# Short groups of the conv projections placed between the long ones, and the last token chunk finished in four pieces

### What is the reference?

```python
b_gate, c_gate, h_in, g_conv = ...          # columns of x @ w_in, 1536 wide each
u = c_gate * h_in
y = sum(w[j] * up[:, j:j + T] for j in range(3)) + b   # up: two earlier inputs, then u
o_conv = b_gate * y                          # then times silu(g_conv)
...
h = einsum('btd,de->bte', m, w_o)
x_new = layernorm(2**0.25 * x + h)           # 2048 wide, weights ln_g, ln_b
```

### What was edited?

In the conv stage the groups of the 64 tokens are built first, get working buffers of their own (cgs, bgs, scs, tbs), and one of the four is put behind the gate group of each block of 512. In the last chunk of 64 tokens the row is handled in four pieces of 512: (r - mean) * ln_g, then * rstd + ln_b; pieces 0 and 1 get their second step on ScalarE and GpSimd, 2 and 3 on VectorE, and each piece has a store of its own. rstd and nmr also get dependency records apart from those of the statistics.

```diff
-        for tb, (t0, tn) in enumerate(TBLK):
+        late = []
+        for tb in (4, 0, 1, 2, 3):
+            t0, tn = TBLK[tb]
+            if tb < 4:
+                k = ci[0] % 2
+                ci[0] += 1
+                cg, bg, sc, tbf = (conv[n][k] for n in ("cg", "bg", "sc", "tb"))
...
+            else:
+                cg, bg, sc, tbf = (conv[n] for n in ("cgs", "bgs", "scs", "tbs"))
...
-            out += group(cmm(1, tb), tn, ev_c)
-            out += group(cmm(2, tb), tn, ev_h)
-            out += group(cmm(0, tb), tn, ev_b)
-            out += group(cmm(3, tb), tn, ev_g)
+            gs = [group(cmm(1, tb), tn, ev_c), group(cmm(2, tb), tn, ev_h), group(cmm(0, tb), tn, ev_b), group(cmm(3, tb), tn, ev_g)]
+            if tb == 4:
+                late = gs
+            else:
+                out += gs[0] + gs[1] + gs[2] + gs[3] + late[tb]
...
+        if tc == 16:
+            def center(db):
+                w = slice(db * 512, (db + 1) * 512)
+                S.add(DVE, STT(rr_[s][0:tn, w], rr_[s][0:tn, w], mv[s][0:tn, 0:1], lng[0:tn, w], ALU.subtract, ALU.mult),
+                      reads=[r_last[db], r_stat[s], r_lg], writes=[r_last[db]])
+
+            def scale(eng, db):
+                w = slice(db * 512, (db + 1) * 512)
+                if eng == DVE:
+                    S.add(DVE, STT(rr_[s][0:tn, w], rr_[s][0:tn, w], rstd[s][0:tn, 0:1], lnb[0:tn, w], ALU.mult, ALU.add),
+                          reads=[r_last[db], r_rstd[s], r_lb], writes=[r_last[db]])
+                else:
+                    S.add(ACT, ACTF(rr_[s][0:tn, w], rr_[s][0:tn, w], AF.Copy, scale=rstd[s][0:tn, 0:1]),
+                          reads=[r_last[db], r_rstd[s]], writes=[r_last[db]])
+                    S.add(POOL, TT(rr_[s][0:tn, w], rr_[s][0:tn, w], lnb[0:tn, w], ALU.add),
+                          reads=[r_last[db], r_lb], writes=[r_last[db]])
+                S.add(SP, DMA(O["y_s"][:, w], rr_[s][0:tn, w]), reads=[r_last[db]], dmasem=d_yl[db])
+            S.add(ACT, ACTF(rstd[s][0:tn, :], mv[s][0:tn, 1:2], AF.Sqrt, bias=epsb[0:tn, 0:1]),
+                  reads=[r_stat[s], r_one], writes=[r_rstd[s]])
+            center(0)
+            S.add(DVE, lambda e: e.reciprocal(out=rstd[s][0:tn, :], in_=rstd[s][0:tn, :]),
+                  reads=[r_rstd[s]], writes=[r_rstd[s]])
+            scale(POOL, 0)
+            center(1)
+            scale(POOL, 1)
+            center(2)
+            scale(DVE, 2)
+            center(3)
+            scale(DVE, 3)
+            break
```

More of the change, by code:

```diff
@@ L858, in build @@
     r_u0 = Res("u0")
+    r_cgs, r_bgs, r_scs, r_tbs = Res("cgs"), Res("bgs"), Res("scs"), Res("tbs")
     r_us = Res("us")
@@ L870, in conv_buffers @@
         conv["sx"] = b("sx", [128, 512], F32, [r_sx])
+        for n, rr in (("cgs", r_cgs), ("bgs", r_bgs), ("scs", r_scs), ("tbs", r_tbs)):
+            conv[n] = b(n, [128, NS], F32, [rr])
         up = conv["up"]
@@ L886, in cmm, with ev_c, ev_h @@
             return mm
-        for tb, (t0, tn) in enumerate(TBLK):
-            st = {}
-            def ev_c(bk, tb=tb, tn=tn, st=st):
-                st["k"] = ci[0] % 2
-                ci[0] += 1
[L893 to L897, removed]
+        late = []
[3 more added lines that the diff above has]
+                k = ci[0] % 2
+                ci[0] += 1
+                cg, bg, sc, tbf = (conv[n][k] for n in ("cg", "bg", "sc", "tb"))
+                rcg, rbg, rsc, rtb = r_cg[k], r_bg[k], r_sc[k], r_tb[k]
+            else:
+                cg, bg, sc, tbf = (conv[n] for n in ("cgs", "bgs", "scs", "tbs"))
+                rcg, rbg, rsc, rtb = r_cgs, r_bgs, r_scs, r_tbs
+            def ev_c(bk, tn=tn, cg=cg, rcg=rcg):
+                S.add(ACT, COPY(cg[:, 0:tn], banks[bk][:, 0:tn]), reads=[bankr[bk]], writes=[rcg])
+            def ev_h(bk, tb=tb, t0=t0, tn=tn, cg=cg, bg=bg, sc=sc, tbf=tbf, rcg=rcg, rbg=rbg, rsc=rsc, rtb=rtb):
                 if tb < 4:
-                    S.add(DVE, TT(conv["up"][:, 2 + t0:2 + t0 + tn], banks[bk][:, 0:tn], conv["cg"][k][:, 0:tn], ALU.mult),
-                          reads=[bankr[bk], r_cg[k]], writes=[r_u[tb]])
+                    S.add(DVE, TT(conv["up"][:, 2 + t0:2 + t0 + tn], banks[bk][:, 0:tn], cg[:, 0:tn], ALU.mult),
+                          reads=[bankr[bk], rcg], writes=[r_u[tb]])
                     ub, o, rr = conv["up"], t0, [r_u[tb], r_u[tb - 1] if tb else r_u0]
@@ L903, in ev_h @@
                     S.add(POOL, COPY(conv["us"][:, 0:2], sconvT[:, :, c]), reads=[r_late], writes=[r_us])
-                    S.add(DVE, TT(conv["us"][:, 2:2 + tn], banks[bk][:, 0:tn], conv["cg"][k][:, 0:tn], ALU.mult),
-                          reads=[bankr[bk], r_cg[k]], writes=[r_us])
+                    S.add(DVE, TT(conv["us"][:, 2:2 + tn], banks[bk][:, 0:tn], cg[:, 0:tn], ALU.mult),
+                          reads=[bankr[bk], rcg], writes=[r_us])
                     ub, o, rr = conv["us"], 0, [r_us]
-                tbf = conv["tb"][k]
                 S.add(DVE, TS(tbf[:, 0:tn], ub[:, o + 2:o + 2 + tn], cwT[:, 2, c:c + 1], ALU.mult, cbT[:, c:c + 1], ALU.add),
-                      reads=rr + [r_late], writes=[r_tb[k]])
+                      reads=rr + [r_late], writes=[rtb])
                 for j in (1, 0):
                     S.add(DVE, STT(tbf[:, 0:tn], ub[:, o + j:o + j + tn], cwT[:, j, c:c + 1], tbf[:, 0:tn], ALU.mult, ALU.add),
-                          reads=rr + [r_late, r_tb[k]], writes=[r_tb[k]])
+                          reads=rr + [r_late, rtb], writes=[rtb])
                 if tb == 3:
@@ L916, in ev_h, with ev_b @@
                     S.add(POOL, COPY(ustail[:, :, c], conv["us"][:, NS:NS + 2]), reads=[r_us], writes=[r_ut])
[L918 to L926, removed]
+            def ev_b(bk, tn=tn, cg=cg, bg=bg, sc=sc, tbf=tbf, rcg=rcg, rbg=rbg, rsc=rsc, rtb=rtb):
+                S.add(ACT, COPY(bg[:, 0:tn], banks[bk][:, 0:tn]), reads=[bankr[bk]], writes=[rbg])
+                S.add(POOL, TT(tbf[:, 0:tn], tbf[:, 0:tn], bg[:, 0:tn], ALU.mult),
+                      reads=[rtb, rbg], writes=[rtb])
@@ L927, in ev_g @@
+            def ev_g(bk, tb=tb, t0=t0, tn=tn, cg=cg, bg=bg, sc=sc, tbf=tbf, rcg=rcg, rbg=rbg, rsc=rsc, rtb=rtb):
                 if tabled:
-                    S.add(ACT, ACTF(sc[:, 0:tn], banks[bk][:, 0:tn], AF.Silu), reads=[bankr[bk]], writes=[r_sc[k]])
+                    S.add(ACT, ACTF(sc[:, 0:tn], banks[bk][:, 0:tn], AF.Silu), reads=[bankr[bk]], writes=[rsc])
                 else:
                     sx = conv["sx"]
-                    S.add(ACT, ACTF(sc[:, 0:tn], banks[bk][:, 0:tn], AF.Exp, scale=-1.0), reads=[bankr[bk]], writes=[r_sc[k]])
+                    S.add(ACT, ACTF(sc[:, 0:tn], banks[bk][:, 0:tn], AF.Exp, scale=-1.0), reads=[bankr[bk]], writes=[rsc])
@@ L932, in ev_g @@
                     S.add(DVE, COPY(sx[:, 0:tn], banks[bk][:, 0:tn]), reads=[bankr[bk]], writes=[r_sx, bankr[bk]])
[L933 to L937, removed]
@@ L938, in conv_pieces @@
-            out += group(cmm(1, tb), tn, ev_c)
-            out += group(cmm(2, tb), tn, ev_h)
-            out += group(cmm(0, tb), tn, ev_b)
-            out += group(cmm(3, tb), tn, ev_g)
+                    S.add(ACT, ACTF(sc[:, 0:tn], sc[:, 0:tn], AF.Ln, bias=1.0), reads=[rsc], writes=[rsc])
+                    S.add(ACT, ACTF(sc[:, 0:tn], sc[:, 0:tn], AF.Exp, scale=-1.0), reads=[rsc], writes=[rsc])
+                    S.add(POOL, TT(sc[:, 0:tn], sc[:, 0:tn], sx[:, 0:tn], ALU.mult), reads=[rsc, r_sx], writes=[rsc])
@@ L942, in conv_pieces @@
+                S.add(POOL, TT(aC[c][:, t0:t0 + tn], tbf[:, 0:tn], sc[:, 0:tn], ALU.mult),
+                      reads=[rtb, rsc], writes=[r_aC[c][tb]])
+            gs = [group(cmm(1, tb), tn, ev_c), group(cmm(2, tb), tn, ev_h), group(cmm(0, tb), tn, ev_b), group(cmm(3, tb), tn, ev_g)]
[3 more added lines that the diff above has]
+                out += gs[0] + gs[1] + gs[2] + gs[3] + late[tb]
         return out
@@ L1043, in build @@
     mtb = [None, None]
-    M.free("cwb1", "cg0", "cg1", "bg0", "bg1", "sc0", "sc1", "tbuf0", "tbuf1", "up", "us", "sx")
+    M.free("cwb1", "cg0", "cg1", "bg0", "bg1", "sc0", "sc1", "tbuf0", "tbuf1", "up", "us", "sx", "cgs", "bgs", "scs", "tbs")
     r_aF = [[Res(f"aF{c}_{tb}") for tb in range(5)] for c in range(12)]
@@ L1360, in build @@
     mv = [bz2(f"mv{i}", [128, 2], F32, [r_stat[i]]) for i in range(NR)]
-    rstd = [bz2(f"rstd{i}", [128, 1], F32, [r_stat[i]]) for i in range(NR)]
-    nmr = [bz2(f"nmr{i}", [128, 1], F32, [r_stat[i]]) for i in range(NR)]
+    r_rstd = [Res(f"rstd{i}") for i in range(NR)]
+    rstd = [bz2(f"rstd{i}", [128, 1], F32, [r_rstd[i]]) for i in range(NR)]
+    nmr = [bz2(f"nmr{i}", [128, 1], F32, [r_rstd[i]]) for i in range(NR)]
+    r_last = [Res(f"last{i}") for i in range(4)]
+    d_yl = [S.dmasem(f"yl{i}") for i in range(4)]
     lng = bz("lng", [128, D], F32, [r_lg])
@@ L1385, in build @@
                            banks[bk][0:tn, :], ALU.mult, ALU.add),
```

(15 more changed lines are left out.)

### What did one profiled run look like?

The page is one execution under the profiler, slowest core; times in us unless marked ns, Lnnn a source line. Parts: engine busy times, 40 slices in busy tenths (PEclk is TensorE's granted clock), DMA queues, the critical chain, the costliest instruction groups (busy, mean ns, idle before and its releaser), DMA issues.

```text
span 3470.2 us, 54169 instructions; the slowest of 8 cores (3448.9 to 3470.2 us)
## 1 busy us (share of the span) xinstructions
PE 3313.1 (95%) x18852; PEld 1656.4 (48%) x19202; DVE 1248.7 (36%) x2052; ACT 899.0 (26%) x1508; POOL 794.4 (23%) x841
## 2 busy tenths in 40 slices
PE   6889999999998999999999999999999999999997
PEld 3545555555544444444444444445554444444443
DVE  1387767677787221212211111111112222111465
ACT  0254545454554111111111111111113331111111
POOL 2222223222223212121210000222221113322233
PEclk9999999999999999999999999999999999999999
DMA  9544343433231221212124343766653115665543
GB/s 163 106 82 81 73 81 70 81 72 71 70 75 32 36 40 32 42 30 44 27 65 112 101 100 77 165 152 145 150 142 56 25 25 121 138 144 139 198 161 117
DMA packets 160657, 315.77 MB, mean 91 GB/s; under 512 B 32112, under 2 KB 67568, under 8 KB 155900
## 3 DMA queue, kind: packets, MB, share of 16 engines
q0 software_dynamic: 48192, 134.54, 23.7%
q1 hardware_dynamic: 112200, 177.76, 16.4%
HBM read 351.46 MB, written 95.32 MB: 129 GB/s over the span
## 4 chain that ended last, share of the span: by engine, by line
PE 88%; issue 3%; DMA 3%; DVE 3%; POOL 1%; ACT 1%; POOLq 0%; DVEq 0%; SPq 0%; ACTq 0%
PE bank L146 88%; DMA xT<-xTp 1%; DMA fv_p<-v 1%; DVE st L181 1%; DVE acc L173 1%; POOL aC L173 0%; DVE pt L173 0%; ACT ge L163 0%; POOL pt L169 0%; POOL ao L173 0%; DMA fk_p<-k 0%; DMA wcb<-wcM 0%; ACT sc L163 0%; ACT pt L163 0%; ACT rl L163 0%
## 5 line engine op out<-in xcount | busy, mean ns | idle before, releaser
L146 PE MATMUL bank<-xT,wcb 128*128 128x512 bf16 (+1 forms) x3757 | 716.4, 342 | 9.7 <-DMA wcb<-wcM 4.6
L146 PE MATMUL bank<-xT,cwb 128*128 128x512 bf16 (+1 forms) x3768 | 697.9, 342 | 15.1 <-DVE us L173 10.0
L146 PE MATMUL bank<-xT,wkqg 128*128 128x512 bf16 (+1 forms) x2828 | 595.7, 345 | 11.4 <-DMA wkqg<-wkqg 4.9
L173 DVE TENSOR_TENSOR mt<-bank,gt 128x512 f32<-128x512 f32 (+1 forms) x240 | 143.5, 598 | 1029.0 <-PE bank L146 918.4
L146 PEld LDWEIGHTS bank<-xT,cwb 128*128 128x128 bf16 x3840 | 325.5, 98 | 374.1 <-issue 16.6
L146 PEld LDWEIGHTS bank<-xT,wcb 128*128 128x128 bf16 x3840 | 327.1, 98 | 367.7 <-issue 9.5
L163 ACT ACTIVATE pt<-st,ncc 128x512 bf16<-128x512 f32 (+4 forms) x492 | 318.5, 649 | 454.1 <-DVE st L181 360.9
L163 ACT ACTIVATE gt<-bank,bm 128x512 f32<-128x512 f32 (+1 forms) x240 | 147.0, 613 | 964.9 <-PE bank L146 960.6
L146 PEld LDWEIGHTS bank<-xT,wkqg 128*128 128x128 bf16 x2880 | 240.5, 98 | 253.8 <-issue 19.1
L181 DVE SCALAR_TENSOR_TENSOR st<-bank,cq 128x512 f32<-128x512 f32 x480 | 290.0, 604 | 102.9 <-PE bank L146 91.4
L173 DVE TENSOR_TENSOR acc<-acc,pt 128x512 f32<-128x512 f32 (+3 forms) x396 | 281.9, 712 | 0.4 <-DVE st L181 0.3
(11 more groups left out here) (135 smaller groups left out, 2541.2 us busy)
## 6 DMA issues: line engine op xcount, KB each, us to landing
m_scr<-mt SPq DMA_DIRECT2D x128, 256.0 KB, 2.1
pv<-m_scr SPq DMA_DIRECT2D x128, 256.0 KB, 5.1
cwb<-wc POOLq DMA_DIRECT2D x12, 2048.0 KB, 16.0
wkqg<-wkqg POOLq DMA_DIRECT2D x11, 1536.0 KB, 17.2
mw<-wm POOLq DMA_DIRECT2D x16, 1024.0 KB, 13.2
x<-xp SPq DMA_DIRECT2D x16, 1024.0 KB, 6.9
y_p<-rr SPq DMA_DIRECT2D x16, 1024.0 KB, 4.8
wcb<-wcC POOLq DMA_DIRECT2D x16, 896.0 KB, 8.8
```

What stands on the lines that cost most here:

```text
L146: return lambda e: e.matmul(out, lhsT=lhsT, rhs=rhs, start=start, stop=stop)
L173: return lambda e: e.tensor_tensor(out=out, in0=in0, in1=in1, op=op)
```

### How fast was the old version?

| what | value |
|---|---|
| median of 3 runs | 3467.82 us (3465.34 to 3468.68) |
| the profiled execution's own time | 3471.86 us |
| span of its slowest core | 3470.2 us (cores 3448.9 to 3470.2) |
| TensorE busy | 3313.1 us, 95% of the span |
| VectorE, ScalarE, GpSimd busy | 36%, 26%, 23% |
| granted TensorE clock, mean of a core | 0.987 to 0.991 of full speed |
| chain of waits that ended last | 88% matmuls, 3% issue, 3% DMA, 3% VectorE |
| store of a product tile, 256 KB, issue to landing | 2.1 us median |

### Faster or slower?

Run time stayed within half a per cent, down by 0.28%.

The changed kernel took 3457.15 us (median of 10 runs), the kernel before 3465.38 us beside it. The ratio is 0.9972, with a 95% interval of 0.9961 to 0.9982: 9.7 us less, between 6.2 and 13.5. (The two medians are over all executions; the ratio leaves out those in which the cores of one die showed a lower granted clock, and without them the medians are 3454.83 and 3465.34 us.) The profiled execution took 3457.61 us, its slowest core's span was 3455.9 us.

The account below looks back on a forecast made before the run. TensorE, busy 95% of the span, was taken to bound the conv stage and final projection, so only its gaps and the end could be won: 3467.8 - 10.0 - 6.8 = 3451 us, range 3446 to 3458.

Parts of the forecast that it names:

- the 6.8 that were counted: End of the kernel: last store going out 4.8 us earlier plus about 2 us for its smaller size, together 6.8 us.
- 10.0 us from the conv channels: Conv stage: TensorE's idle 1.00 us per channel, 10.0 us in 10 occurrences, goes once long blocks separate the short groups.
- Nothing counted for channel 0, because it runs inside attention: Conv channel 0, which runs inside attention: no gain or loss counted there.
- The last store goes out 4.8 us earlier: End: pieces on VectorE (five operations of 0.68 us), ScalarE and GpSimd put the last store near 3460, not 3464.80.
- About 2 us more from a smaller last store: End: last store carries a quarter of the bytes; a 256 KB store lands in 2.1 us, so about 2 us off.
- The way to the other side: 44 switches from short to long groups at 0.4 us: Conv stage: each switch exposes a weight load and refill, 18 us in all, eating both gains and leaving 3469 us.

### Why was the prediction right, and by how much its terms were off?

The prediction was 3451 us, 16.8 us less, in a range of 3446 to 3458; the kernel took 3457.15 us, by the ratio 9.7 us less (6.2 to 13.5). The direction held, and the mechanism held in the conv stage; the gain was over-estimated at the end of the kernel, where 3.8 us came of the 6.8 that were counted. The time lies 0.9 us inside the upper end of the range: a wide range covered this error.

The main cause of the measured gain is the time that TensorE lost at the end of every conv channel. VectorE's product for the 64 later tokens, which frees a PSUM bank, waited for a tiny GpSimd copy queued behind a 1.27 us product, and TensorE's next group waited for that bank: its first matmul started 0.97 us behind the one before, in place of 0.03. With the short groups apart, the ten periods from channel 1 to 11 came down from 582.34 to 571.20 us on every core. That the copy was the cause of most of it is shown by moving that one line ahead in the old kernel: the same stretch came down to 572.95 us. The last 1.7 us belong to a smaller pause of 0.18 us per channel inside the row of short groups.

Point by point:

- *10.0 us from the conv channels.* The mechanism was right and the size a little low: 11.1 us in ten periods. That it came so near is partly luck. The idle time it was read from, 1.00 us per channel, comes from a trace with matmul records missing; complete records of the same execution give 7.8 us, a view that counts neither the whole step from start to start (0.94 us lost per channel) nor the second pause (0.18 us).
- *Nothing counted for channel 0, because it runs inside attention.* This was wrong by about 2 us. The last attention head took 92.6 us before (median over cores) and 93.8 us after, and over all kernels with channel 0's short groups spread among its long ones 92.9 to 96.1 us. With channel 0 alone put back in the old order it took 90.9 to 92.6 us again.
- *The last store goes out 4.8 us earlier.* It measured 3.7 us: from the start of the last residual sum to the issue of the last store 12.0 us before, 8.3 us after. The step that failed took VectorE's operation at 0.68 us while GpSimd works on other pieces beside it. Two of them took 1.50 and 1.74 us. With all pieces on VectorE every operation took 0.73 or 0.74 us, and the last one ended at the same point (8.2 us): what GpSimd took over, it cost VectorE again. The Trainium skill, page "GPSIMD Engine Reference", section 1 "Specifications", states that GpSimd shares its SBUF interfaces with VectorE and that they contend when VectorE's instruction has two SBUF inputs; these operations have two, and the trace agrees, with 1.50 and 1.74 us against 0.74.
- *About 2 us more from a smaller last store.* This gave 0.1 us. The step read the 5.4 us from the store's issue to the end of the span as the time of the transfer, which had landed after 4.1. Two other things held the end, and both ended there within 0.05 us of each other: SyncE's closing list of 88 semaphore waits, 0.049 us each, which ran on without a stop, and GpSimd's closing DRAIN, which ended 4.99 us after its last sum. The smaller store did land sooner (2.2 us), but four more semaphores made the list 92 waits, 0.2 us longer, and the span ended 5.3 us after the issue; the 0.1 us are 0.3 us that the last steps among the engines took less, in code that was not changed, minus those 0.2. With the list passed ahead of the last stores, the end of the kernel shrank by 1.55 us, from 13.63 to 12.08 us, and then GpSimd's DRAIN held it.
- *The way to the other side: 44 switches from short to long groups at 0.4 us.* It did not happen; TensorE shows no idle time before the conv matmuls after the change, the first long matmul starts 0.03 us behind the last short one, and the ten periods hold 40 such switches and still came down by 11.1 us.

Together, the stretches behind the start give 12.0 us less; the new order of the conv groups alone gave 9.1 us, and the last chunk in pieces alone shortened the end by 3.8 us. In both of these, 0.3 us are the quicker last steps among the engines. The measured 9.7 us (6.2 to 13.5) is consistent with that. A difference of 2 us or so in the total cannot be read here: the part of the kernel before the conv stage, which no version changed, differed by up to 24 us between cores of one execution, and the slowest core sets the time.

### What carries over to other kernels?

When a wide engine idles at a short group, follow the chain one engine further than the named releaser: here VectorE was named, but a 0.19 us copy in GpSimd's queue decided, and moving it ahead was worth as much as the whole reordering: from the first conv matmul to the end 10.3 us less, against 9.1. Before splitting a closing pass over two engines, look whether they slow each other, and before counting on a shorter last transfer, look at what the issuing engine still has to do behind it, and when the other engines are done. Where slowest-core totals scatter, cut the traces of all cores at common events and compare stretches.

### What did the runs show of the hardware that was not expected?

- A semaphore wait that is already satisfied costs SyncE 0.049 us; 88 to 92 of them at the end of the program took 4.4 to 4.5 us and covered the landing of the last store.
- GpSimd's DRAIN at the end of the program ended 4.99 us after its last sum, in all eight kernels on all cores. In the kernel before it ended together with the list; with the list passed early it set the end of the span.
- VectorE's two-input operation on 64x512 elements went from 0.74 us to 1.50 and 1.74 us beside GpSimd's sums. GpSimd's sums took 1.57 us each (3.15 for two), where a quarter of its whole-row sum before, 4.49 us, is 1.12 us.
- The ten conv periods, in which TensorE is the limit, repeat across cores and executions to 0.03 us in 582, while the start of the same kernels differs by up to 24 us between cores.
